# A two-layer S5 and gMLP trunk on 8 cores: the S5 output products ordered bank by bank

### Which function is being tuned?

```python
def s5_branch(xs, ..., c_re, c_im, d_skip, w_glu, b_glu, h0):
    # xs: (B, L, 1024), 64 groups of 16 channels, each with a complex diagonal state of 64
    bu = einsum('blgh,gph->blgp', xf, b_bar)
    _, hs = lax.associative_scan(_ssm_combine, (a_full, bu), axis=1)      # h[t] = a_bar*h[t-1] + bu[t]
    y = einsum('blgp,ghp->blgh', hs, c_mat).real + d_skip * xf
    z = jax.nn.gelu(y)
    return z * jax.nn.sigmoid(z @ w_glu + b_glu), hs[:, -1]
# each of the 2 layers: norm -> projections to U, V, S, GA, GB -> gMLP branch and s5_branch
#   -> gated sum -> output projection -> norm -> squared-ReLU MLP; a final norm at the end
```

### What does the change do?

On TensorE the banks are now worked from the last to the first. For tile 0 all within-block products still come first and then all state products, in the new order of banks; for tiles 1 to 7 each bank gets its within-block products and straight after them its state products. A bank is taken when its own products begin, where before all four of a tile were taken ahead of the first. ScalarE evicts in the same order, and waits ahead of each bank for that bank's products, where before it waited once, for the last bank's. The number and shapes of the products and evictions stay.

```diff
--- before.py
+++ after.py
@@ -534,18 +534,22 @@
                     ys = kt_bank[l, k + 1]
                 else:
                     ys = banks.take(e, act_done, ("zs", l, 7))
-                yb = [banks.take(e, act_done, ("z", l, k, b)) for b in range(4)]
+                yb = {}
                 W, _ = tc_view(s)
                 e.wait_ge(act_done, act_done.at(("kt", l, k)))
                 e.wait_ge(dve_done, dve_done.at(("ktd", l, k)))
-                for b in range(4):
-                    for tau in range(2 * b + 2):
-                        lo = max(tau, 2 * b)
-                        n = 2 * b + 2 - lo
-                        h.matmul(yb[b][:, 256 * (lo - 2 * b):512].rearrange("p (i b c) -> p i b c", i=n, b=16), lhsT=KTx[:, k % 4, tau, :],
-                                 rhs=place(k, lo - tau, n), start=(tau == 0), stop=(tau == 0), skip_group_check=(tau > 0))
-                e.wait_ge(dve_done, dve_done.at(("chain", l)))
-                for b in range(4):
+
+
+                within = [(), (), (), (3, 2, 1, 0)] if k == 0 else [(b,) for b in range(4)]
+                for b in (3, 2, 1, 0):
+                    for wb in within[b]:
+                        yb[wb] = banks.take(e, act_done, ("z", l, k, wb))
+                        for tau in range(2 * wb + 2):
+                            lo = max(tau, 2 * wb)
+                            n = 2 * wb + 2 - lo
+                            h.matmul(yb[wb][:, 256 * (lo - 2 * wb):512].rearrange("p (i b c) -> p i b c", i=n, b=16), lhsT=KTx[:, k % 4, tau, :],
+                                     rhs=place(k, lo - tau, n), start=(tau == 0), stop=(tau == 0), skip_group_check=(tau > 0))
+                    e.wait_ge(dve_done, dve_done.at(("chain", l)))
                     for i2 in range(2):
                         for ri in range(2):
                             for q in range(4):
@@ -1059,8 +1063,8 @@
             for k in range(8):
                 if k < 7:
                     kernel_evac(l, k + 1)
-                e.wait_ge(mm_done, mm_done.at(("y", l, k, 3)))
-                for b in range(4):
+                for b in (3, 2, 1, 0):
+                    e.wait_ge(mm_done, mm_done.at(("y", l, k, b)))
                     done(h.activation(out=place(k, 2 * b, 2), in_=pst_of["z", l, k, b][:].rearrange("p (i b c) -> p i b c", i=2, b=16),
                                       func=AF.Gelu_apprx_tanh), ("z", l, k, b))
                 e.wait_ge(mm_done, mm_done.at(("y", l, k, 4)))
```

### What did one profiled run look like?

How to read it: one execution, slowest core, us unless ns; L and a number is a source line. 1 busy time by engine, 2 the same in 40 slices (tenths; PEclk the granted TensorE clock), 3 DMA queues, 4 the chain that set the end, 5 groups by cost and what they waited for, 6 DMA issues and landing times.

```text
span 2310.2 us, 38252 instructions; the slowest of 8 cores (2283.2 to 2310.2 us)
## 1 busy us (share of the span) xinstructions
PE 1970.2 (85%) x13512; PEld 1084.6 (47%) x13512; DVE 1353.6 (59%) x2976; ACT 881.6 (38%) x1779; POOL 156.2 (7%) x203
## 2 busy tenths in 40 slices
PE   1437969976898968999999997996689999999996
PEld 0215435543454534545555543553345555555553
DVE  5764888782267356665347288888225833434358
ACT  4663634322337433342217464432233742121212
POOL 1001001100000001101100100100000000000000
PEclk9968989987899989999999998998789999999998
DMA  9632224521653235775436422210155222222213
GB/s 200 129 97 48 47 44 70 74 46 58 125 118 44 30 67 105 123 128 92 74 79 167 102 48 38 38 31 17 59 124 126 38 37 37 37 37 37 38 19 147
DMA packets 156444, 171.87 MB, mean 74 GB/s; under 512 B 7712, under 2 KB 151200, under 8 KB 156128
## 3 DMA queue, kind: packets, MB, share of 16 engines
q0 software_dynamic: 91728, 99.40, 27.7%
q1 hardware_dynamic: 31088, 50.71, 7.0%
q10 hardware_dynamic: 33440, 19.31, 3.3%
HBM read 225.32 MB, written 32.96 MB: 112 GB/s over the span
## 4 chain that ended last, share of the span: by engine, by line
PE 68%; DVE 17%; DMA 6%; ACT 4%; issue 4%; ACTq 1%; DVEq 0%; POOL 0%; POOLq 0%; SPq 0%
PE ps L335 50%; DVE sb_arena L1159 9%; PE ps L336 7%; PE ps L545 3%; DMA sb_wts<-w_in 2%; DMA sb_wts<-w_ada 2%; PE ps L470 2%; DVE sb_arena L762 2%; PE ps L553 2%; PE ps L449 1%; PE ps L357 1%; ACT sb_bA L1064 1%; ACT sb_aux L630 1%; DVE sb_aux L1178 1%; DVE sb_aux L1159 1%
## 5 line engine op out<-in xcount | busy, mean ns | idle before, releaser
L335 PE MATMUL ps<-sb_hb,sb_wts 128*128 128x416 bf16 (+2 forms) x4480 | 916.0, 345 | 131.0 <-ACT sb_bA L963 51.8
L335 PEld LDWEIGHTS ps<-sb_hb,sb_wts 128*128 128x128 bf16 x4480 | 434.8, 99 | 492.4 <-issue 168.4
L335 PE MATMUL ps<-sb_bA,sb_wts 128*128 128x416 bf16 (+1 forms) x1680 | 337.2, 341 | 12.3 <-DVE sb_x L1205 8.0
L1205 DVE SCALAR_TENSOR_TENSOR sb_x<-ps,sb_mod,sb_x 128x416 f32<-128x416 f32 (+1 forms) x400 | 247.6, 642 | 166.7 <-PE ps L336 166.6
L335 PE MATMUL ps<-sb_bB,sb_wts 128*128 128x416 bf16 (+1 forms) x1680 | 333.3, 339 | 5.7 <-DVE sb_bB L1159 5.7
L969 ACT ACTIVATE sb_tb<-ps 128x416 bf16<-128x416 f32 (+1 forms) x320 | 156.8, 515 | 348.9 <-PE ps L336 328.7
L335 PEld LDWEIGHTS ps<-sb_bA,sb_wts 128*128 128x128 bf16 x1680 | 165.5, 99 | 144.2 <-issue 18.7
L335 PEld LDWEIGHTS ps<-sb_bB,sb_wts 128*128 128x128 bf16 x1680 | 164.3, 98 | 135.2 <-issue 7.4
L336 PE MATMUL ps<-sb_hb,sb_wts 128*128 128x416 bf16 (+3 forms) x640 | 219.9, 344 | 0.0
L1159 DVE TENSOR_TENSOR sb_arena<-sb_arena,sb_s5c 128x512 f32<-128x512 f32 (+1 forms) x276 | 169.3, 646 | 14.4
L933 ACT ACTIVATE sb_hb<-sb_x 128x416 bf16<-128x416 f32 (+1 forms) x200 | 91.4, 535 | 172.6 <-DVE sb_x L1205 127.7
(11 more groups left out here) (143 smaller groups left out, 1753.9 us busy)
## 6 DMA issues: line engine op xcount, KB each, us to landing
sb_wts<-w_ff POOLq DMA_DIRECT2D x64, 512.0 KB, 8.3
sb_wts<-w_ada POOLq DMA_DIRECT2D x48, 512.0 KB, 8.8
sb_wts<-w_in POOLq DMA_DIRECT2D x40, 512.0 KB, 10.3
sb_x<-xT SPq DMA_DIRECT2D x8, 1664.0 KB, 21.3
sb_wts<-tctab POOLq DMA_DIRECT2D x16, 640.0 KB, 4.1
xs<-sb_x SPq DMA_DIRECT2D x4, 1664.0 KB, 6.1
sb_x<-xs SPq DMA_DIRECT2D x4, 1664.0 KB, 20.0
yT<-sb_x SPq DMA_DIRECT2D x4, 1664.0 KB, 6.3
```

The lines of the kernel that those rows point to most:

```text
L335: h.matmul(bank[:, 0:tn], lhsT=wts[:, s, k, 128 * mm:128 * mm + 128], rhs=bufk(src, k, t0, tn), start=(k == 0), stop=False)
L1205: done(h.scalar_tensor_tensor(out=x[:, m, 0:hc], in0=p[:, 0:hc], scalar=mod[:, gate + m, 0:1], in1=x[:, m, 0:hc], op0=ALU.mult, op1=ALU.ad ...
```

### How fast was the old version?

| | |
|---|---|
| three timed runs | 2328.68, 2331.01 and 2596.66 us |
| median | 2331.01 us |
| profiled execution, its own time | 2311.71 us |
| span of the slowest core in it | 2310.2 us (all cores: 2283.2 to 2310.2) |
| TensorE matmul busy | 1970.2 us, 85% |
| VectorE busy | 1353.6 us, 59% |
| ScalarE busy | 881.6 us, 38% |
| chain that ended last, by engine | PE 68%, DVE 17%, DMA 6%, ACT 4%, issue 4% |
| of it, by line | L335 50%, L1159 9%, L545 3%, L553 2%, L1064 1% |

### What did the forecast say?

The prediction took TensorE, standing still for ScalarE at each tile's end, as the bound. Gaining 43 us from twelve waits and 2 to 5 us at the GLU, less 6 us for added changes, it netted 41 us: 2290 us, range 2270 to 2314.

### Faster or slower?

Faster: a run takes 2.5% less time than it did.

| | before | after |
|---|---|---|
| timed runs | 2324.82, 2328.68, 2331.01, 2596.66; median 2329.85 us | 2262.96, 2266.7, 2267.48, 2272.39; median 2267.09 us |
| ratio, 95% interval | | 0.9745 [0.9707, 0.9782] |
| profiled execution, its own time | 2311.71 us | 2262.96 us |
| spans of the 8 cores in it | 2283.2 to 2310.2 us | 2240.1 to 2261.4 us |
| mean granted clock of the cores | 0.927 to 0.944 | 0.948 to 0.951 |

The change is faster: 1 - 0.9745 of 2330 us is 59 us (51 to 68 by the interval). The two profiled executions lie 49 us apart.

What follows compares the result with a forecast made beforehand.

Steps and rivals of the forecast that it cites:

- That the waits would go: S5 output tiles: TensorE's six waits per layer for ScalarE's evictions, 11.6 us a layer, about 1.9 us each, would go.
- some 3 us: Within a tile after the change: the bank needing the previous tile's end is taken third, some 3 us into the tile.
- That the clock loss hangs on the waits: Products right after each S5 tile wait: 5.74 us instead of 4.06, so 1.7 us of lower clock per wait.
- The added changes between full products and those of 32 columns: TensorE in 14 tiles: six more changes of product kind each, 0.07 us apiece, 6 us lost.
- The start of the GLU projection: Wait ahead of the GLU projection: 1 us of 2.1 goes, perhaps with its clock loss, 2 to 5 us gained.
- The sum of these parts: S5 tiles of two layers: 12 waits x (1.9 + 1.7) = 43 us gained, against 6 us for added changes.
- The total: Whole kernel: net gain 41 us, 1.8%; chance 0.31 of over 2% faster, 0.67 within 2%, 0.02 over 2% slower.
- The strongest way to slower: S5 tiles: 84 added changes at 0.32 us cost 27 us, clock loss stays, 1 us wait per tile, 13 saved; 2345 us.

### Why was the prediction right, and where its sizes were off?

The kernel got faster because TensorE no longer stands still for ScalarE at the end of each of the S5 branch's tiles. Before, a tile's first output product waited for the eviction of the tile before, 1.9 us or a little more, six times in a layer, and the 20 products after such a wait took 5.74 us in most cases instead of 4.06. After, a tile takes 7.1 us instead of 10.1, and the S5 output stages of the two layers together are 33 us shorter by the mean of the cores (75.6 + 78.8 us to 60.7 + 60.5 us).

- **That the waits would go:** right. All twelve are gone, on every core. The prediction named two reasons, evictions beside the products and the late taking of the bank that needs the previous tile's end. They are not two halves of the gain; either is nearly enough. With the evictions put back behind the last product and banks taken late, no tile waited, only the wait ahead of the GLU projection came back (2.1 us), and the kernel took 0.9823 of the time before [0.9754, 0.9893]. With all banks taken first and evictions early, 0.43 us of the 1.9 stayed in most tiles, and it took 0.9836 [0.9746, 0.9926]. With both undone it took 1.0008 [0.9964, 1.0052], with waits of 1.9 us again. So the reversed order alone gains nothing. It serves the late taking: with banks taken late in the old order, small groups first, a wait of 0.72 us was left (0.9888 [0.9808, 0.9967]). The bank that needs the previous tile's end was asked for 4.5 us into the tile, not "some 3 us", so there was more room than the prediction counted on.

- **That the clock loss hangs on the waits:** right, and its price was right for the core that it was read from. With redundant products filling the waits of the kernel before, the 20 products fell from 5.74 to 4.05 us although the banks came free no earlier, and the kernel took 0.9919 of the time before [0.9887, 0.995]. The prediction priced every one of twelve waits at 1.7 us, 20 us in all. Its rows are of core 6, the slowest, where all twelve waits cost that much. On the 8 cores of that trace, 69 of 96 waits did, 14.5 us for the mean core, and the filled waits won back 14.5 us as well. The other 27 waits cost no clock: on core 0, 20 products right after a wait of the same length took 4.05 us at a granted clock of 1.00, where those after the waits of core 6 had 0.70 over their 5.74 us. The timeline of core 0 up to 565 us shows the first 15 of them, 0.21 us each:

```profile
562.15 3.08 PE L545 MATMUL ps<-sb_bA,sb_aux 128*128 128x512 bf16 x15 [1.91 <-ACT sb_bA L1067]
```

  The Trainium skill, TensorE: Matmul & The Clock Gate, "A second HAM failure mode: psum-queue depth-cycling", describes short idling between groups of matmuls, as they cycle through banks, that makes the clock swing between its two levels; this case's traces agree, with 5.74 against 4.05 us for the same 20 products.

- **The added changes between full products and those of 32 columns:** estimated at 0.07 us each, 6 us in all. They cost 0.107 us: with all within-block products of a tile ahead of all its state products, a tile took 6.47 us instead of 7.11. For 84 changes that is 9 us. The Trainium skill, TensorEngine Tiling (Array Packing), "Key Properties", says that changing the tiling mode drains TensorE; the trace agrees in that six changes cost 0.64 us.

- **The start of the GLU projection:** estimated at 2 to 5 us. The wait ahead of it fell from 2.1 to 0.7 us in each layer, 2.9 us in all, and the projection itself got 3.1 us shorter, 1.6 us for each start that now kept the upper clock: 6 us.

- **The sum of these parts:** 43 us less 6 us, 37 us, for the tiles, and 41 us with the GLU's start. The slowest core of each profile shows 159.7 us to 123.0 us for both layers' stages, 36.7 us, of which 2.9 us are the shorter waits ahead of the GLU, so 34 us for the tiles. With the 9 us for the added changes that is the 43 us of the prediction: on the slowest core the price per wait held. The two are different cores, 6 and 4, and the one after has a DMA wait of 6.1 us where the one before has 4.4. The mean core had lost less before: 23.3 us in waits and 14.5 us of clock behind them, against which stand the 9 us for the added changes, and its stages gained 33 us with the 2.9 us ahead of the GLU.

- **The total:** this step missed. The prediction took these parts for all of the gain, 41 us, and gave a gain within 2% a chance of 0.67 and one of over 2% only 0.31. The timed gain was 59 us (51 to 68), 2.5%. The median 2267.09 us lies 3 us below the range of 2270 to 2314 us, while 0.9745 of the 2331 us that the range started from is 2272 us, just inside. By the mean of the cores the traces show 36 us in the parts that were predicted, 4.8 us in the stage behind the GLU projection (output projection, norm and first MLP group) and 3.6 us scattered, whose causes no run settles, so that the mean spans differ by 44.6 us and the profiled times by 48.8. The other 10 us lie between the profile and the timed runs: the kernel before took 2311.71 us where it was profiled and 2324.8 to 2331.0 us in three timed runs. So the mechanism that was forecast accounts for 36 us by the mean of the cores and 40 us from slowest core to slowest core, less than the 47 us that 2% are, and what carried the gain past 2% stays open. Beside runs of the kernel before that were faster (median 2311.43 us), even the variant without the interleaving came to 0.9787 only.

- **Why the kernel before varies** stays open. It took 2299 to 2332 us on the two chips of the experiments, and the variant with all the waits back 2309 to 2333 us, while three variants repeat closely: late taking with block evictions 2269.3 to 2270.1 us, the change without the interleaving 2260.4 to 2262.9 us, filled waits 2291.2 to 2294.0 us. But late taking in the old order, whose waits of 0.72 us cost no clock in its trace, also spread, from 2274 to 2294 us. Clock lost after the twelve waits, at 1.7 us each, can't be all of it: core 6 of the profile had lost it at every one and took 2310.2 us, less than the timed runs of 2325 to 2331 us. Only one execution of each kernel was traced.

- **The strongest way to slower** (each change between kinds 0.32 us, the clock low, 1 us of wait left for a tile) did not come: 0.107 us, the clock up, no wait.

### What carries over to other kernels?

Where a rotation of buffers makes a group of work wait for the end of the one before, ask which of its buffers is truly late, take each buffer just ahead of its first use, and put the largest work that needs only free buffers first; here that, with the state products of the first two banks also ahead of the late one, covered a block of evictions of 2.07 us. Price a repeated short wait on TensorE with the products behind it, not with the idle time alone, and look at all cores, as the clock did not fall after every wait: 12 of 12 on the slowest core, 69 of 96 on all. Interleave unlike kinds of products only where something waits for it: here it cost 0.64 us a tile, and the kernel with the other parts of the change and without the interleaving had the shortest stage (57.1 and 56.5 us). The Trainium skill, Perfetto Trace Analysis, "Matmuls", tells to rotate independent groups through banks so that one's evacuation overlaps the next's products; the runs agree and add that rotation is not enough where all of a group's banks are claimed ahead of its first product and evicted behind its last (1.9 us of waiting a tile).

### What did the runs show of the hardware?

- Waits of the same 1.90 us in one kernel were followed by eight products of the largest bank in 1.78 us (granted clock 1.00) or in 3.36 us (0.50): whether the granted clock falls is not settled by the wait's length alone. In the kernel before, 69 of 96 waits of 1.9 to 2.15 us were followed by products at the lower level. With early eviction alone all 96 waits of 0.4 to 0.7 us, and with late taking in the old order all 96 of 0.7 to 1.0 us, were followed by products at the upper level.
- A change between products over the full array and those of 32 columns cost 0.107 us of TensorE's time, by the mean of the two directions, though 0.32 us or 0.21 to 0.23 us of idle time show before the weight load at each.
